# Token groups of 512, 512 and 128 columns in the two output projections of a streaming encoder

### What does this kernel compute?

```python
# layer 0: attention (A) and convolution (B) side by side, then one output projection
out = jnp.concatenate([att.reshape(Bsz, T, A_WIDTH), conv_out], axis=-1) @ w_out   # 1024 x 1024
yp = yp + mp
yp = yp + swiglu(rmsnorm(yp, ffn_norm[li]), ffn_w_in[li], ffn_w_out[li])
# layer 1: gated linear recurrence (C), then its output projection
o = rmsnorm(o, gn_g).reshape(Bsz, T, C_WIDTH).astype(h.dtype) * jax.nn.silu(gx)
return o @ w_out, S.astype(h.dtype)                                               # 1024 x 1024
# residual add and SwiGLU as in layer 0, then the final RMSNorm
```

### What does the change do?

Within a block of either output projection, the three groups of token columns have 512, 512 and 128 columns in place of 384 each. The additions to `X` have the same widths. The waits ahead of the first block ask for the thirds, or tiles of 128 tokens, that the wider groups cover: the first group of the second projection waits for two thirds of the cut activations, the second group for all three.

```diff
+WIDE = (512, 512, 128)
...
+        wide = lambda n: slice(512 * n, 512 * n + WIDE[n])
...
+        def product_cols(out, slot, cols):
+
+            mm = None
+            for k in range(KT):
+                wh, wl = WH[:, slot, tile(k)], WL[:, slot, tile(k)]
+                nc.tensor.matmul(out, wh, hh(k, cols), start=(k == 0), stop=False)
+                nc.tensor.matmul(out, wh, hl(k, cols), start=False, stop=False)
+                mm = nc.tensor.matmul(out, wl, hh(k, cols), start=False, stop=(k == KT - 1))
+            return mm
...
-                    product(PS[:, 3 * m + n, 0:TH], slot, n).then_inc(s_xo, 1)
+                    product_cols(PS[:, 3 * m + n, 0:WIDE[n]], slot, wide(n)).then_inc(s_xo, 1)
...
-                    xs = X[:, blk, third(n)]
-                    dve.tensor_tensor(xs, xs, PS[:, 3 * m + n, 0:TH], ALU.add).then_inc(s_x, 1)
+                    xs = X[:, blk, wide(n)]
+                    dve.tensor_tensor(xs, xs, PS[:, 3 * m + n, 0:WIDE[n]], ALU.add).then_inc(s_x, 1)
...
-                pe.wait_ge(s_hlo, H_AB + n + 1)
-                pe.wait_ge(s_alo, 2 * NB + min(TPT * (n + 1), PT_TILES))
+                pe.wait_ge(s_hlo, H_AB + min(n + 2, N3))
+                pe.wait_ge(s_alo, 2 * NB + min(4 * (n + 1), PT_TILES))
...
-            proj_pe(pe, T, lambda n: pe.wait_ge(s_hlo, H_C + 2 * (n + 1)))
+            proj_pe(pe, T, lambda n: pe.wait_ge(s_hlo, H_C + 2 * min(n + 2, N3)))
```

### What does the profiler show before the change?

One profiled execution on the slowest core, in us unless ns is written; L12 is line 12 of the kernel. 1 busy time (PEld: TensorE's weight loads), 2 busy tenths in 40 slices (PEclk: granted clock), 3 DMA queues, 4 the chain that ended last, 5 costly groups with the idle time before them and its releaser, 6 DMA issues.

```text
span 3367.8 us, 45153 instructions
## 1 busy us (share of the span) xinstructions
PE 3161.1 (94%) x17988; PEld 3004.2 (89%) x17988; DVE 1456.8 (43%) x2451; ACT 727.1 (22%) x1160; POOL 96.9 (3%) x88
## 2 busy tenths in 40 slices
PE   6997989997999999999899999996979999999997
PEld 5996456797999999999799999996979999999996
DVE  6887333325333333333545455454352333333335
ACT  3121445513111111111311111220131111111111
POOL 3000000001000000000100000000010000000001
PEclk9998958998999999999899999996989999999998
DMA  3112410110111111110201111100201111111111
GB/s 120 45 44 70 153 41 1 69 44 32 45 41 41 44 44 44 44 39 32 94 33 39 39 40 39 40 33 21 100 26 56 38 39 45 44 39 44 38 44 57
DMA packets 47748, 163.11 MB, mean 48 GB/s; under 512 B 8416, under 2 KB 15888, under 8 KB 44768
## 3 DMA queue, kind: packets, MB, share of 16 engines
q1 hardware_dynamic: 42992, 148.45, 13.1%
q10 hardware_dynamic: 3456, 8.91, 0.7%
q0 software_dynamic: 1136, 3.27, 0.5%
HBM read 143.28 MB, written 18.92 MB: 48 GB/s over the span
## 4 chain that ended last, share of the span: by engine, by line
PE 89%; DVE 5%; issue 2%; ACT 2%; POOL 1%; DMA 1%; DVEq 0%; POOLq 0%; ACTq 0%; SPq 0%
PE PS L513 19%; PE PS L514 19%; PE PS L515 19%; PE PS L755 5%; PE PS L757 5%; PE PS L756 5%; PE PS L1406 4%; PE PS L1136 2%; PE PS L1167 2%; DVE HF L624 1%; PE PS L1149 1%; PE PS L1160 1%; PE PS L1118 1%; POOL SQ L425 1%; DVE HBL L634 1%
## 5 line engine op out<-in xcount | busy, mean ns | idle before, releaser
L513 PE MATMUL PS<-HAH,WH 128*128 128x384 f32 x1872 | 649.6, 347 | 27.0 <-issue 9.7
L514 PE MATMUL PS<-HAL,WH 128*128 128x384 f32 x1872 | 634.4, 339 | 0.0
L515 PE MATMUL PS<-HAH,WL 128*128 128x384 f32 x1872 | 633.8, 339 | 0.0
L513 PE MATMUL PS<-HBH,WH 128*128 128x384 f32 x1872 | 626.3, 335 | 0.0
L514 PE MATMUL PS<-HBL,WH 128*128 128x384 f32 x1872 | 626.2, 335 | 0.0
L515 PE MATMUL PS<-HBH,WL 128*128 128x384 f32 x1872 | 626.1, 334 | 0.0
L501 DVE TENSOR_TENSOR WL<-WR,WH 128x1024 fp32r<-128x1024 f32 x200 | 243.0, 1223 | 568.5 <-ACT WH L496 567.0
L513 PEld LDWEIGHTS PS<-HAH,WH 128*128 128x128 f32 x1872 | 358.4, 191 | 29.1 <-issue 19.9
L514 PEld LDWEIGHTS PS<-HAL,WH 128*128 128x128 f32 x1872 | 358.6, 192 | 9.7 <-issue 8.7
L755 PE MATMUL PS<-UH,WH 128*128 128x384 f32 x1056 | 360.3, 341 | 5.2 <-issue 5.0
L756 PE MATMUL PS<-UL,WH 128*128 128x384 f32 x1056 | 359.0, 340 | 0.0
(11 more groups left out here) (200 smaller groups left out, 2776.0 us busy)
## 6 DMA issues: line engine op xcount, KB each, us to landing
WR<-w_fi_in SPq DMA_DIRECT2D x88, 512.0 KB, 3.6
WR<-w_fo_in SPq DMA_DIRECT2D x44, 512.0 KB, 3.5
WR<-w_c_in SPq DMA_DIRECT2D x32, 512.0 KB, 4.2
WR<-w_ab_in SPq DMA_DIRECT2D x20, 512.0 KB, 3.6
CACHES<-k_cache_in SPq DMA_DIRECT2D x8, 1024.0 KB, 6.8
CACHES<-v_cache_in SPq DMA_DIRECT2D x8, 1024.0 KB, 5.0
X<-x_t_in SPq DMA_DIRECT2D x3, 1536.0 KB, 10.7
x_spill<-X SPq DMA_DIRECT2D x1, 4608.0 KB, 12.3
```

What stands on the lines that cost most here:

```text
L513: nc.tensor.matmul(out, wh, hh(k, third(n)), start=(k == 0), stop=False)
L514: nc.tensor.matmul(out, wh, hl(k, third(n)), start=False, stop=False)
L515: mm = nc.tensor.matmul(out, wl, hh(k, third(n)), start=False, stop=(k == KT - 1))
```

### How fast was the old version?

| what | value |
|---|---|
| time, median of 3 runs | 3363.05 us |
| lowest and highest run | 3358.95 and 3372.21 us |
| profiled execution: span from first to last instruction | 3367.8 us |
| profiled execution: its own time | not listed apart from its span |
| TensorE matmuls busy | 3161.1 us, 94% |
| VectorE busy | 1456.8 us, 43% |
| ScalarE busy | 727.1 us, 22% |
| TensorE's share of the chain of waits that ended last | 89% |
| mean granted TensorE clock | 0.954 |

### What happened to the run time?

The edit cost 0.66% of the run time.

With the change the kernel takes 3391.09 us (median of six runs, 3386.84 to 3393.80) against 3367.63 us before (six runs, the three of the table above among them; 3358.95 to 3378.18). The ratio is 1.0066, with a 95% interval of 1.0047 to 1.0084, that is 16 to 28 us slower. The profiled execution took 3386.84 us, with a span of 3385.1 us (before: 3367.8); the mean granted clock is 0.955 (before: 0.954).

What follows compares the result with a forecast made beforehand. The prediction took TensorE to bound both projections. Blocks add 17.6 us, the second projection's late start 3.4, and earlier last additions save 0.7: about 20 us more, so 3383 us, between 3372 and 3392.

Steps and rivals of the forecast that it cites:

- 128 columns at 112 ns: Narrow group of each projection block: a 128-column matmul is bound by its weight load, 112 ns instead of a break-even 67.
- weak point: The 111 ns pairs were plain fp32; an fp32r tile's load might need less, with a 128-column matmul at 67 ns.
- 512 columns at 227 ns: Wide groups of each projection block: a 512-column matmul takes 213 + 13 = about 227 ns, its weight load hidden.
- A block 1.10 us longer, 17.6 us in all: Both projections: a block becomes 24 x (227 + 227 + 112) = 13.58 us, 1.10 more; sixteen blocks add 17.6 us.
- The second projection starts 3.4 us later: Start of the second projection: it waits until two thirds are cut; one third takes 2 x 1.75 us on VectorE.
- 2 x 1.75 us: Ahead of the second projection: VectorE's time to cut one third of the activations, given as 3.4 us more.
- The last addition of each projection ends 0.35 us sooner: End of each projection: the last addition has 128 columns instead of 384, perhaps 0.35 us sooner, twice.
- The sum, about 20 us: Whole kernel: 17.6 for the blocks + 3.4 for the late start - 0.7 for the last additions.
- The time, 3383 us, between 3372 and 3392: Whole kernel: forecast time and range after adding about 20 us.
- The 0.68 for slower: Whole kernel: chance 0.68 for slower, against 0.28 for within 0.5% and 0.04 for faster.
- The way to the other side: Narrow groups: if a 128-column matmul takes 67 ns, blocks cost what they did; with the late start about 3366 us.

### Why was the prediction right?

The main cause of the slowdown is that a matmul of 128 columns doesn't hide the load of the next weight tile. In the kernel before, 72 matmuls of 384 columns made up a block (the work for 128 output features), one every 173 ns, with each load hidden. The change leaves 72 loads but gives 24 of them a stream of only 53 ns, and those pairs stand 111 ns apart. The block grows from 12.48 to 13.62 us, and sixteen blocks cost 16 x 1.14 = 18.2 us of the 21.0 us by which the two projections grew in the profiled executions. With only 64 weight columns loaded in that group the pairs fell to 60 ns and a block to 12.41 us. With groups of 512, 384 and 256 columns the pairs of the narrowest group took 120 ns for twice the columns, and a block 12.52 us. Those two runs show the cause. One thing they leave together: with fewer weight columns a matmul also writes fewer partitions, and no run changes one alone. That sixteen columns of stream needed the same 111 ns a pair as 128 speaks for the load.

The Trainium skill, page "TensorE: Matmul & The Clock Gate", section "LDWEIGHTS (loading the stationary operand)", gives a load's time as its columns divided by 1.2, in ns. An estimate from that is 107 ns for 128 columns and 53 for 64. The traces agree at the clock of 2.4 GHz: 111 ns with 128 weight columns, and with 64 a pair needs 60 ns, where the stream alone is 53, so the load takes no more than 60. At 1.2 GHz a pair with 128 weight columns took 213 ns, so the figure is that of the higher clock.

Point by point:

- **128 columns at 112 ns.** The prediction took this from sixteen pairs of 16 columns that stood 111 ns apart, and from two first loads after a gap 0.12 us apart. Measured: 111 ns. So 16 and 128 columns need the same time, and the stream isn't the limit. Those sixteen pairs were plain fp32 and the projection's are fp32r, which the prediction named as its weak point; the load turned out to be the same.
- **512 columns at 227 ns.** Measured: 226 ns. The prediction added the 13 ns between 173 and 160 ns as a fixed term per matmul, and that held at 256 columns too: 120 ns, 107 + 13.
- **A block 1.10 us longer, 17.6 us in all.** Measured: 1.14 and 18.2 us. Some 0.1 us a block lies at the step from the narrow group back to 512 columns: the first group of a block ends 5.57 us behind the narrow one's end, the second 5.42 us behind the first's.
- **The second projection starts 3.4 us later.** Measured: 3.3 us, since the wait ahead of it went from 5.84 to 9.17 us. (The prediction's own 2 x 1.75 us would be 3.5; its 3.4 fits the distance between the cuts in the trace, 3.34.) With the changed waits alone, and groups of 384, it was 9.2 us too, and that stretch grew by 4.0 us, 0.7 of it from a longer spell at 1.2 GHz. The first projection showed no such wait: with the waits alone it took 100.00 us, as before.
- **The last addition of each projection ends 0.35 us sooner.** It took 0.55 us and now takes 0.29: 0.26 us, twice.
- **The sum, about 20 us.** 18.2 + 3.3 - 0.5 = 21.0, and the two projections, cut out of the traces from an unchanged instruction ahead to one behind, grew by 8.77 and 12.21 us, 20.98 together. The medians differ by 23.5 us, with an interval of 16 to 28. The other 2.5 us aren't resolved: runs of the unchanged kernel spread from 3358.95 to 3378.18 us.
- **The time, 3383 us, between 3372 and 3392.** Measured: 3391.09 us, 0.9 us inside the upper end. Of the 8.1 us over 3383, 4.6 come from the base, which was 3363.05 us in three runs and 3367.63 in six. The mechanism was right to about a microsecond; that the time itself stayed in the range is partly luck. The 0.68 for slower by more than 0.5% fits the 0.66% measured, but the interval begins at 0.47%.
- **The way to the other side,** a load short enough to hide behind 128 columns, is what halving the loaded columns produced (in a kernel that leaves out part of the result): 3371.55 us, 3 us over the kernel before run beside it. That is the size of the late start, though the interval of the ratio (0.9997 to 1.0031) includes no change. The prediction had put this case at 3366 us on a base of 3363.

### What carries over to other kernels?

When a product is cut into groups of columns, count the weight loads and compare the shortest stream with a load, not the columns with each other: equal columns and equal instructions can still cost more. The price of a load can be read before any change, from pairs with a stream too short to matter; here sixteen pairs of 16 columns gave it within 1 ns. If wide groups are wanted, share the rest out so that the narrowest is still longer than a load (512, 384 and 256 here), and remember that a wider first group also waits for more of its input.

### What did the runs show of the hardware that was not expected?

The 13 ns that matmuls of 256, 384 and 512 columns take beyond their columns at 2.4 GHz are absent at 1.2 GHz. There 384 columns take 320 ns (nine matmuls from 2362.98 to 2365.86 in the kernel before), just one column per cycle, while at 2.4 GHz they take 173 instead of 160. With 64 weight columns, a matmul of 128 columns took 60 ns, only 7 beyond its 53. Nothing run here says what the 13 ns are.

A weight load follows the granted clock: with the narrow group first, the pairs of 128 columns that open the second projection at 1.2 GHz stand 213 ns apart (six steps from the first to the last of these loads), nearly twice the 111 ns:

```profile
2369.83 0.34 PEld L673 LDWEIGHTS PS<-HAL,WH 128*128 128x128 f32 x1
2370.05 0.33 PEld L674 LDWEIGHTS PS<-HAH,WL 128*128 128x128 f32 x1
...
2371.11 0.33 PEld L673 LDWEIGHTS PS<-HAL,WH 128*128 128x128 f32 x1
```

How long TensorE stays at 1.2 GHz once the second projection begins varied between kernels from about 3.9 to about 7.3 us, and moved a stretch by 0.7 to 1.6 us. An effect of that size ahead of a projection can't be read from a single trace.
